# Two stages of a transformer kernel rearranged: the delta rule's inversion in 64-row halves, and the choice of experts with head 0 ahead of the memory's roots

## The diff under test

**Delta rule.** At all levels but the last, both blocks that join lie within rows 0 to 63 or within rows 64 to 127. The two diagonal 64x64 quarters are now stored one above the other: tiles `x_c`, `y_c`, `b_c`, `m_c` of 128 partitions x 8 heads x 64 columns. `m_c` is made by two copies on ScalarE. Each 128x128 matmul of a level becomes two of 64x64, one for partitions 0 to 63 and one for 64 to 127, and VectorE's and ScalarE's operations on a group have 256 columns in the place of 512. At the fifth joined level the folded `y_c` goes back into the 128-column `y` (two operations a group, one for each half), whose fourth quarter has been cleared by a MEMSET; the last level makes only the one quarter off the diagonal, with 64x64 matmuls and operations on 64 partitions. The masks that are loaded (`levels`) have 64 columns a level. TensorE's loop over the levels is written out.

**Choice of experts.** Head 0 runs ahead of the roots on VectorE and on ScalarE, the scaled copies run ahead of both on ScalarE, and TensorE makes the scores of head i+1 ahead of turn i of the memory's work.

```diff
@@ MemoryBeside
-        self.inverse_row.on_scalar(act)
-        self.inverse_col.on_scalar(act)
         for layer, name in ((0, "ev_mem_norm"), (1, "od_mem_norm")):
...
+    def invert_on_scalar(self, act):
+        self.inverse_row.on_scalar(act)
+        self.inverse_col.on_scalar(act)
@@ choose_experts, scalar
                     ins.then_inc(raised, 1)
+                    if i == 0:
+                        beside.invert_on_scalar(act)
@@ tensor
-                    if i == 0:
-                        beside.prepare_on_tensor(pe)
+                scores(0)
+                beside.prepare_on_tensor(pe)
+                for i in range(PEER_HEADS):
+                    if i + 1 < PEER_HEADS:
+                        scores(i + 1)
                     beside.on_tensor(pe, i)
@@ vector
-                beside.prepare_on_vector(dve, ch)
-                for i in ch.loop(PEER_HEADS, 6 + 1 + 5 + 1 + 3 + 1 + 1 + 1 + 1 + 1):
+                head(0)
+                beside.prepare_on_vector(dve, ch)
+                for i in ch.loop(PEER_HEADS - 1, steps):
+                    head(i + 1)
@@ delta_chunk
+    source, made_at = (lower, upper) if direction == 0 else (upper, lower)
...
+        x_c, y_c, b_c, m_c = (s.sb(n, list(side)) for n in ("x_c", "y_c", "b_c", "m_c"))
@@ tensor
-                            mm = nc.tensor.matmul(ps_a[:, h], b[:, h], x[:, h], start=True, stop=True)
+                            if last:
+                                mm = nc.tensor.matmul(ps_a[made_at, h, 0:HALF], m_t[source, h, made_at], x_c[source, h],
+                                                      start=True, stop=True)
+                                continue
+                            for rows in (lower, upper):
+                                mm = nc.tensor.matmul(ps_a[rows, h, 0:HALF], b_c[rows, h], x_c[rows, h], start=True, stop=True)
...
-                                nc.tensor.matmul(ps_b[:, h], y[:, h], z[:, h], start=True, stop=True)
+                                for rows in (lower, upper):
+                                    nc.tensor.matmul(ps_b[rows, h, 0:HALF], y_c[rows, h], z_c[rows, h], start=True, stop=True)
...
-                with pe.Fori(0, LEVELS - 2) as i:
+                for i in range(LEVELS - 2):
                     level(i)
@@ scalar
+                act.wait_ge(masked, 1)
+                for rows in (lower, upper):
+                    nc.scalar.activation(m_c[rows], m_t[rows, :, rows], ACT.Copy).then_inc(compacted, 1)
@@ vector
+                dve.sem_inc(masked, 1)
+                v.memset(y[made_at, :, source], 0.0)
...
-                    tt(group(y, g), one, group(b, g), ALU.subtract).then_inc(begun, 1)
+                    tt(group(y_c, g), one, group(b_c, g), ALU.subtract).then_inc(begun, 1)
...
+                for g in range(2):
+                    dve.wait_ge(half_made, (LEVELS - 3) * 2 + (g + 1))
+                    tt(group(x_c, g), group(x_c, g), group(ps_b, g)[:, :, 0:HALF], ALU.subtract)
+                    for rows in (lower, upper):
+                        ins = tt(group(y, g)[rows, :, rows], group(y_c, g)[rows], group(ps_c, g)[rows, :, 0:HALF], ALU.subtract)
+                    ins.then_inc(folded, 1)
+                for g in range(2):
+                    dve.wait_ge(half_made, (LEVELS - 2) * 2 + (g + 1))
+                    ins = v.tensor_scalar(group(y, g)[source, :, made_at], group(ps_c, g)[source, :, 0:HALF], -1.0, None, ALU.mult)
```

More of the change, by code:

```diff
@@ L2210, in _, with scores @@
             def _(pe):
-                for i in range(PEER_HEADS):
+                def scores(i):
                     pe.wait_ge(staged, i * 2 + 2)
@@ L2800, in delta_chunk @@
     upto, before = k.const("upto")[:, half], k.const("before")[:, half]
-    mask_at = direction * LEVELS * P
+    mask_at, side = direction * LEVELS * HALF, (P, H, HALF)
+    lower, upper = slice(0, HALF), slice(HALF, P)
+    source, made_at = (lower, upper) if direction == 0 else (upper, lower)
     with Stage(nc, "delta") as s:
         gc, ec, kc, el, bc = (s.sb(n, [P, H]) for n in ("gc", "ec", "kc", "el", "bc"))
-        dt, eg, m_t, a_t, x, y, b = (s.sb(n, wide) for n in ("dt", "eg", "m_t", "a_t", "x", "y", "b"))
+        dt, eg, m_t, a_t, y, b = (s.sb(n, wide) for n in ("dt", "eg", "m_t", "a_t", "y", "b"))
+        x_c, y_c, b_c, m_c = (s.sb(n, list(side)) for n in ("x_c", "y_c", "b_c", "m_c"))
         z, kb, vb, qd = (spare[:, at:at + 4].rearrange("p c (g d) -> p (c g) d", d=P) for at in range(0, 16, 4))
@@ L2906, in _ @@
                 nc.scalar.activation(kc[:], kc[:], ACT.Exp).then_inc(decayed, 1)
-                with act.Fori(0, LEVELS - 1) as i:
+                act.wait_ge(masked, 1)
+                for rows in (lower, upper):
+                    nc.scalar.activation(m_c[rows], m_t[rows, :, rows], ACT.Copy).then_inc(compacted, 1)
+                with act.Fori(0, LEVELS - 2) as i:
                     for g in range(2):
                         act.wait_ge(joined, i * 2 + (g + 1))
-                        nc.scalar.activation(group(z, g), group(ps_a, g), ACT.Copy).then_inc(zed, 1)
+                        nc.scalar.activation(group(z_c, g), group(ps_a, g)[:, :, 0:HALF], ACT.Copy).then_inc(zed, 1)
+                for g in range(2):
+                    act.wait_ge(joined, (LEVELS - 2) * 2 + (g + 1))
+                    nc.scalar.activation(group(z_c, g)[made_at], group(ps_a, g)[made_at, :, 0:HALF], ACT.Copy).then_inc(zed, 1)
             @block.vector
@@ L2976, in _ @@
                         fold(i, g).then_inc(folded, 1)
-                fold(LEVELS - 2, 0, last=True)
-                ch.then(fold(LEVELS - 2, 1, last=True))
+                for g in range(2):
+                    dve.wait_ge(half_made, (LEVELS - 3) * 2 + (g + 1))
+                    tt(group(x_c, g), group(x_c, g), group(ps_b, g)[:, :, 0:HALF], ALU.subtract)
+                    for rows in (lower, upper):
+                        ins = tt(group(y, g)[rows, :, rows], group(y_c, g)[rows], group(ps_c, g)[rows, :, 0:HALF], ALU.subtract)
+                    ins.then_inc(folded, 1)
+                for g in range(2):
+                    dve.wait_ge(half_made, (LEVELS - 2) * 2 + (g + 1))
+                    ins = v.tensor_scalar(group(y, g)[source, :, made_at], group(ps_c, g)[source, :, 0:HALF], -1.0, None, ALU.mult)
+                ch.then(ins)
                 dve.sem_inc(level_in, 1)
@@ L3002, in delta_rule @@
         state = sb("gd_state", [P, GDN_HEADS, P])
-        k.levels = sb("gd_levels", [P, 2 * LEVELS * P])
+        k.levels = sb("gd_levels", [P, (2 * LEVELS + 1) * HALF])
         masks_here = st.enter_context(nc.semaphore("masks_here"))
         q, kk = proj[:, 0:8], proj[:, 8:16]
-        half = LEVELS * P
+        half = LEVELS * HALF
         delta_prepare(k, proj, k_tok, v_tok, ba, beta, log_decay, (masks_here, [
-            (k.levels[:, at:at + half], k.args["levels"][:, at:at + half]) for at in (0, half)]), back)
+            (k.levels[:, here], k.args["levels"][:, here]) for here in (slice(0, half), slice(half, 2 * half + HALF))]), back)
         for direction, order in ((0, (0, 1)), (1, (1, 0))):
@@ L3492, in shape_constants @@
             levels.append(same & ((p // b) % 2 == (0 if forward else 1)) & ((f // b) % 2 == (1 if forward else 0)))
-    masks = np.asarray(np.concatenate(levels, axis=1), np.float32)
+    within = lambda m: np.concatenate([m[:HALF, :HALF], m[HALF:, HALF:]], axis=0)
+    masks = np.asarray(np.concatenate([within(m) for m in levels + [p == f]], axis=1), np.float32)
     return np.concatenate([np.asarray(found[name], np.float32) + np.zeros((P, width), np.float32) for name, width in CONSTS], axis=1), masks
```

33 lines of the change are left out of this document (21 added, 12 removed).

## What the kernel has to compute

```
diff = g[..., :, None] - g[..., None, :]
decay = jnp.where(lower_incl, jnp.exp(jnp.where(lower_incl, diff, 0.0)), 0.0)
m = jnp.where(strict, jnp.einsum('bhncd,bhnsd->bhncs', k_beta, k) * decay, 0.0)
t_inv = lax.linalg.triangular_solve(eye + m, jnp.broadcast_to(eye, m.shape), left_side=True, lower=True,
                                    unit_diagonal=True)
u = t_inv @ (v * beta[..., None])
w = t_inv @ (k_beta * jnp.exp(g)[..., None])
```

```
s = jnp.einsum("blhsk,hsnk->blhsn", q, sub_keys.astype(F32))
s1, i1 = lax.top_k(s[..., 0, :], PEER_TOPK)
s2, i2 = lax.top_k(s[..., 1, :], PEER_TOPK)
```

## Baseline

| | us |
|---|---|
| median of 3 runs (lowest, highest) | 4326.81 (4324.41, 4327.6) |
| the profiled execution | 4328.19 |
| its span in the trace | 4326.5 |
| TensorE busy in the span | 3944.5 (91%) |
| VectorE busy | 2574.4 (60%) |
| ScalarE busy | 1635.3 (38%) |
| first delta chunk, 3297.6 to 3362.9 | 65.3 |
| choice of experts, its first transfer to the start of its last head, 941.1 to 1115.4 | 174.2 |

### Profiler output for the unedited kernel

The page is one execution under the profiler, slowest core; times in us unless marked ns, Lnnn a source line. Parts: engine busy times, 40 slices in busy tenths (PEclk is TensorE's granted clock), DMA queues, the critical chain, the costliest instruction groups (busy, mean ns, idle before and its releaser), DMA issues. The chain is left out here.

```text
span 4326.5 us, 65739 instructions
## 1 busy us (share of the span) xinstructions
PE 3944.5 (91%) x24776; PEld 3505.0 (81%) x24776; DVE 2574.4 (60%) x3842; ACT 1635.3 (38%) x2082; POOL 85.9 (2%) x133
## 2 busy tenths in 40 slices
PE   8989789988569999999999999898998788999999
PEld 8964589976358888888888888897998678899889
DVE  5688655448876556565565655543785554565454
ACT  4123334331134444444454444432342113343343
POOL 0002000000000000000000000000000000000000
PEclk9999899989899999999999999998998899999999
DMA  6443244433256565665656655454341004543335
GB/s 218 154 136 122 78 156 156 133 126 117 97 194 208 187 210 182 212 207 189 210 192 198 213 187 180 144 180 151 120 140 43 1 0 137 167 142 127 118 117 166
DMA packets 183391, 650.29 MB, mean 150 GB/s; under 512 B 24904, under 2 KB 27336, under 8 KB 180944
## 3 DMA queue, kind: packets, MB, share of 16 engines
q1 hardware_dynamic: 180960, 626.06, 44.1%
q0 software_dynamic: 2016, 19.92, 1.3%
q10 hardware_dynamic: 144, 0.52, 0.0%
HBM read 623.35 MB, written 23.09 MB: 149 GB/s over the span
## 5 line engine op out<-in xcount | busy, mean ns | idle before, releaser
L2509 DVE TENSOR_TENSOR dense_weights_trailing<-weight_ring,dense_weights_leading 128x1024 fp32r<-128x1024 f32 x512 | 624.2, 1225 | 561.7 <-ACT dense_weights_leading L2473 560.8
L419 DVE TENSOR_TENSOR held_trailing<-weight_ring,held_leading 128x1024 fp32r<-128x1024 f32 x440 | 537.8, 1228 | 508.8 <-ACT held_leading L414 506.4
L2473 ACT ACTIVATE dense_weights_leading<-weight_ring 128x1024 fp32r<-128x1024 f32 x512 | 538.5, 1058 | 684.3 <-PE dense_down L2463 352.5
L414 ACT ACTIVATE held_leading<-weight_ring 128x1024 fp32r<-128x1024 f32 x440 | 464.6, 1058 | 790.9 <-PE lin_in_acc L547 244.7
L2441 PE MATMUL dense_up<-pe_parts,dense_weights_leading 128*128 128x512 f32 x2048 | 721.9, 400 | 23.6 <-DVE dense_weights_trailing L2509 14.7
L2463 PE MATMUL dense_down<-dense_weights_leading,dense_act_parts 128*128 128x512 f32 x2048 | 630.8, 389 | 0.0
L2441 PE MATMUL dense_up<-pe_parts,dense_weights_trailing 128*128 128x256 f32 x2048 | 553.9, 281 | 0.0
L2441 PEld LDWEIGHTS dense_up<-pe_parts,dense_weights_leading 128*128 128x128 f32 x2048 | 379.0, 188 | 117.5 <-issue 21.6
L2463 PEld LDWEIGHTS dense_down<-dense_weights_leading,dense_act_parts 128*128 128x128 f32 x2048 | 384.5, 188 | 79.3
L2463 PE MATMUL dense_down<-dense_weights_trailing,dense_act_parts 128*128 128x512 f32 x1024 | 398.7, 389 | 0.0
L2441 PEld LDWEIGHTS dense_up<-pe_parts,dense_weights_trailing 128*128 128x128 f32 x2048 | 387.8, 189 | 10.0
(11 more groups left out here) (712 smaller groups left out, 6804.6 us busy)
## 6 DMA issues: line engine op xcount, KB each, us to landing
weight_ring<-in_w_experts SPq DMA_DIRECT2D x512, 512.0 KB, 4.2
weight_ring<-in_w_in SPq DMA_DIRECT2D x176, 512.0 KB, 3.4
weight_ring<-in_w_out SPq DMA_DIRECT2D x112, 512.0 KB, 3.8
weight_ring<-in_w_att SPq DMA_DIRECT2D x64, 512.0 KB, 3.4
weight_ring<-in_w_gate SPq DMA_DIRECT2D x40, 512.0 KB, 3.4
weight_ring<-in_w_key SPq DMA_DIRECT2D x32, 512.0 KB, 3.5
weight_ring<-in_w_value SPq DMA_DIRECT2D x32, 512.0 KB, 3.5
weight_ring<-in_w_query SPq DMA_DIRECT2D x32, 512.0 KB, 4.2
```

Of the source, the lines that this page charges most:

```text
L414: self.nc.scalar.activation(leading, x, ACT.Copy).then_inc(self.led, 1)
L419: return self.nc.vector.tensor_tensor(trailing, x, leading.bitcast(F32), ALU.subtract)
L2473: nc.scalar.activation(ring.leading[:, b], ring.ring[:, b], ACT.Copy).then_inc(split_led, 1)
L2509: v.tensor_tensor(ring.trailing[:, b], ring.ring[:, b], ring.leading[:, b].bitcast(F32), ALU.subtract).then_inc(ring.split, 1)
```

## A guess before measuring

One sequence of stages was taken to bound the kernel, here the inversion's TensorE-VectorE circle and VectorE in the choice of experts. Chunks -57 and experts -13 from 4328.2 give 4258, 4257 as median; range 4240 to 4316.

## On the chip

| | before | changed |
|---|---|---|
| median (lowest to highest) | 4327.2 (4324.41 to 4328.48) | 4256.15 (4251.06 to 4259.22) |
| profiled execution, its span | 4328.19, 4326.5 | 4258.97, 4257.3 |
| a level at full clock | 6.11 | 3.40 |
| the five levels, chunks 1 to 4 | 30.60, 30.76, 30.75, 30.81 | 18.10, 17.97, 18.62, 17.65 |
| first three chunks, start to start | 65.3, 72.4, 66.6 | 50.4, 57.7, 52.4 |

A forecast was written before the change was run, and what follows sets the result against it.

The forecast's parts named there:

- The level: Delta rule's inversion: one level takes 3.30 us for 6.11, TensorE's 40 quarter pairs 2.46 and VectorE's folds with waits 0.84.
- The clock: Inversion levels: about 1.4 levels a chunk run at half clock, costing +3.0 us a chunk (0 to 6).
- the MEMSET: Start of the inversion: clearing y on VectorE's path takes near 0.5 us, +0.35 after a short idle is subtracted.
- rival of the half clock: Inversion: quarter work does not raise the clock, chunks gain about 0, only the experts' -13 remains: 4314, chance 0.15.
- The fifth level's split fold: Fifth inversion level: folding y in two operations of 64 partitions instead of one adds 0.33 us.
- The last level: Last inversion level: only one off-diagonal quarter is made, 3.4 us for 5.4, -2.0 a chunk.
- The start: Inversion from mask to first join: 2.4 us for 4.4; -1.6 a chunk with the MEMSET's cost.
- The experts: Choice of experts: head 0 moved into VectorE's wait ahead of the roots gains 13 us (11 to 18.5).
- The new wait of head 1: Choice of experts: at head 1's end VectorE waits 5.0 us for ScalarE, which stands at the eviction ahead of the exponential.
- quarters take turns: Inversion: two quarters do not run together, a level takes 5.5 us: 4293, chance 0.17.
- Waiting out each change of quarter: Inversion: each result must be delivered before another quarter starts, 0.28 us a matmul, a level 12: 4419, chance 0.05.
- the instruction supply of the written-out loop: TensorE's level loop: code flows at 12 KB a level, given no price (0 to 0.3 us a level).

The follow-up runs named there:

- the two other orders: Changed kernel with each group's four lower quarters before its upper ones, 4279.56; and with lower quarters of both products first plus unneeded matmuls ahead of the inversion, 4285.54.
- warm: Changed kernel with 6 or 10 unneeded 128x128 matmuls ahead of the inversion, while TensorE waits for VectorE: 4245.54, ratio 0.9821.
- topk_only: Kernel before with only the choice-of-experts part of the change: 4316.63, ratio 0.9977.
- the quarters apart: Changed kernel with the lower quarters of both of a group's products first, then all upper ones: 4342.77, ratio 1.0036.
- turns: Changed kernel with the loops over quarters and heads swapped, so a group's four lower quarters precede its four upper ones: 4279.56, ratio 0.9888.
- exp_first: Changed kernel with ScalarE's evictions of the memory's turns behind a head's exponentials instead of ahead: 4244.39, ratio 0.9809.

## Review

### Why the prediction was right

Forecast 4257, measured 4256. The mechanism was right in both places: pairs of quarters, and head 0 in the wait with a new wait behind it. That the sum fits to one microsecond is luck. On the profiled execution it was -57 for the chunks and -13 for the experts; the traces have -59.4, -6.0 ahead of the chunks and -3.9 behind them. The terms, one by one:

- **The level: 3.30 forecast, 3.40 measured.** Pairs of quarters were taken at 0.056 and came at 0.058, so TensorE's part is 2.54 for 2.46; VectorE's part is 0.86 for 0.84 (whose four terms add up to 0.83). That it is the pairing and not the size was shown by the two other orders: 4.10 and 4.82 at the same clock for the same records.
- **The clock: +3.0 a chunk forecast; measured 0.65, 0.53, 1.14 and 0.20 on the first level.** This is the term that was sized wrong. It supposed 1.4 levels at half clock; the clock came up within the first. In the first chunk the five levels so gave 12.5 in the place of 10.7.
- **What stands against it lies beside the levels.** Ahead of the mask the first chunk lost 1.15, where 0.35 for the MEMSET was all that was forecast: the product of keys and queries ran at half clock. The clock also fell behind the levels, in the second chunk (14.13 for 12.92 before, in the stretch from the values' product) and ahead of the values' product in the fourth (16 records in 3.48, for 2.05 before). The forecast had no term for full-size products that lose the clock, except in its rival of the half clock. The clearing of semaphores took 1.5 in the third chunk. So the chunks gave 15.0, 14.7, 14.3 and 15.4 for a forecast of 14.3.
- **The fifth level's split fold: +0.33 forecast, +0.43 measured** (3.84 for 3.41). **The last level: 3.4 forecast, 3.60 measured. The start: 2.4 forecast, 2.53 measured.** The MEMSET was put at 0.35; it is 0 on the path in the first chunk and some 0.7 in that of warm, where no wait follows it (14.48 for 13.76).
- **The experts: -13 forecast, -11.5 measured in the stage.** ScalarE was supposed to load the root's table between mean and root, 8.2 in all; it loaded it in the wait, and from mean to head 1 it was 972.42 - 965.15 = 7.3, so 0.9 better. The new wait of head 1 was forecast in its place and for its cause, at 5.0; it was 6.68, so 1.7 worse. And the lead was not simply kept: head 3 lost 1.50 to the next eviction. By the time of the delta rule the lead in the profiled execution was 6.0, while in topk_only the whole time shows 11.2.
- **The rivals.** That quarters take turns was priced at 4293. Here they don't, and even a kernel that leaves 4 neighbours on one quarter pays 23 of those 36 us, some 4 of them by the clock: its level is 4.10 and not 5.5, since TensorE begins the other quarter early. That the half clock stays through the inversion did not happen in this kernel. It did with the quarters apart, at 4343 and so slower than before; that run pairs less too, so it does not test the price of 4314. The row that the prediction read for this rival as one of one-column matmuls (3267.7 to 3288.2) also holds 26 records of 128 columns among its 90. Waiting out each change of quarter is refuted by the pairs 0.01 apart. No run separates the instruction supply of the written-out loop; since full-clock levels are 3.40, all but 0.1 of a level is told without it.

### What to carry to other kernels

In this kernel work that fills half of the array in both directions ran at twice the rate of a single quarter (a pair in 0.058, for one record in 0.058) when neighbouring matmuls alternated between the diagonal quarters, so the loop over quarters is best written innermost. Read the granted clock of a stretch beside its busy share: a stretch that was 100% busy stayed at half speed for 38.6 us, and a few unneeded matmuls in a wait ahead of it were worth more (by the ratios 50 us with the quarters apart and 5.6 in the changed kernel) than a shorter chain in it (3.5). When work moves ahead of a wait, look at what the engine that answers it has standing in front: here ScalarE's evictions took back 8.2 of what the move gave, and two swapped statements brought it back. And look at what a stage shares with all others: here two more semaphores moved a clearing of 1.5 us to another place.

### What the runs showed of the hardware

- TensorE starts the records of one 64x64 quarter while some three records of the other quarter, issued before them, are still to start (turns, 3311.96 to 3312.13): 16 records took 0.46 when quarters alternated, 0.575 with 8 and 8.
- The same loop held the granted clock at 0.50 for 38.6 us with TensorE 100% busy, and at 1.00 for 23.9 us when it was entered at 1.00 (levels of 7.80 and 4.82).
- ScalarE loaded the root's table ahead of the semaphore that the root waits for: at 960.36, for a mean of 965.15. The exponentials' table was not loaded ahead of theirs: in exp_first the load at 983.54 stands behind a wait of 15.10. In the code a semaphore increment follows that wait ahead of the exponentials, and nothing follows the root's; whether that decides it was not tried.
- Two quarters with results on different partitions of one PSUM bank run at the rate of two banks: 8 pairs in 0.46 and a level of 3.40 in both; with two banks the records of a pair start 0.01 apart.
